# Turning the merge and the feed-forward input in two column halves, in an attention and recurrence block on eight cores

## The chip, the cores and the metric

The kernel runs on the 8 cores of one Trainium2 chip, each with 64 of the 512 tokens as its own; the cores exchange nothing. The time is that of the slowest core in microseconds on the device; a kernel's figure is the median of its runs. Engines: PE (TensorE, with PEld for its weight loads), DVE (VectorE), ACT (ScalarE), POOL (GpSimd) and SP, which here issues the transfers.

## The reference, cut to what matters

One block of width 1024. An input product feeds eight heads of stick-breaking attention and eight heads of a recurrence; the two results are merged by gates, projected, normalised and added to the input; a gated feed-forward network of width 2816 follows. All in float32. The change lies behind the two branches:

```python
merged = (jax.nn.sigmoid(gate_sb) * (o_sb @ w_branch_sb[l])
          + jax.nn.sigmoid(gate_rw) * (o_rw @ w_branch_rw[l]))
h = h + rms_norm(merged @ w_out[l], norm_mix_post[l])
f = rms_norm(h, norm_ffn_pre[l])
f = (jax.nn.silu(f @ w_ffn_gate[l]) * (f @ w_ffn_up[l])) @ w_ffn_down[l]
h = h + rms_norm(f, norm_ffn_post[l])
```

## The kernel before, in words

Each core reads its own 64 tokens and those ahead of them, 528 rows in all. Three stages follow each other.

The first stage makes keys and values for all rows, in 17 units (products in three parts of split precision, line 1157). The second runs the inverses, the chunks of the recurrence and the attention, in an order written out by hand for each engine (`ORDER_PE` and its companions); into it are spread the products for the core's own tokens. The third, the tail, is written in plain sequence and is where the change lies.

From the second stage on every weight of the own tokens is one of 111 *own units*: rows of 128 x 1024 (or 768) that one load of 512 (or 384) KB brings. Unit n is a product of 128 input features with 1024 columns, done in two halves that stand above each other in PSUM: partitions 0 to 63 hold columns 0 to 511 of the 64 tokens, partitions 64 to 127 the columns 512 to 1023 (`own_unit`, line 1220 and after, the products on line 1228). The units come in this order: r and q (0 to 8), the gates, the two branches, `W_OUT` (33 to 40, the projection), `W_FFN` (41 to 88, gate and up in three column pieces q), `W_DOWN` (89 to 110). SP issues their loads in the same order (`load_own`, line 526), each into a buffer of a ring, and ahead of each it waits until the unit that last used the buffer has been done (`own_used`). All loads go through one queue of SP's.

In the tail the engines hand a tile round:

- DVE makes `m0` (gate times attention branch, line 1106), `m1` (gate times recurrence branch, line 1108) and `merged`, their sum (line 1110), each over 128 x 512.
- PE turns `merged` in four 128 x 128 transposes (`turn`, line 1235) into PSUM bank 7, and ACT copies the bank to `mgT` (line 837). Block c of the turned tile holds, for both halves h of the columns, the features of unit k = 4h + c.
- PE does the 8 units of `W_OUT` in the order k = 0 to 7. ACT squares and sums the result (line 832), PE folds the two halves' sums (line 1519), ACT takes the root (line 834), DVE the reciprocal (line 1114).
- DVE makes the feed-forward input `f_in` in `ztok` (line 1122), PE turns it into bank 5, ACT copies it to `fT` (line 841), and PE starts the units of `W_FFN`. The residual (`out_gain`, `out_res`, lines 1124 and 1126) is made behind `f_in`; the sum of its squares is folded after the first four feed-forward units.
- The feed-forward products run piece by piece; the down product follows, with its own sum of squares, and DVE writes the result to `resid` (line 1143). SP stores it in two halves (line 554).

While PE waits in the tail it is given idle products, `keep_clock` (line 1285, ones times a constant, 128 columns, into a bank that nobody reads); `KEEP` has their numbers, six in front of the merge, three behind its turn, three behind the projection, five before the turn of the feed-forward input and three behind it (the entry 11 is not used).

Of the kernel before, what the change touches and what calls it, by code (L numbers as in the profile page):

```python
# [15 lines left out]
P = 128  # L16
# [139 lines left out]

WARM = 128
KEEP = (6, 3, 3, 11, 5, 3)

def upto(steps, kind, n, step):
# [8 lines left out]
def build(nc, xt_in, w_a, w_own, w_ffn2, w_down, decay_up, aaa_up, gate_up, vecs, gains, x_own, kf, kb, out):  # L171
    with ExitStack() as ctx:
# [313 lines left out]
        def cur(k):  # L486
# [2 lines left out]
        rstd = small[0:OWN, 8:8 + HEADS]  # L489

        TAIL_ACT = ["mgT", "out_sq", "out_root", "fT", "f_sq", "f_root", "root_set", "down_sq", "down_root"]
        TAIL_DVE = ["gains", "x_gain", "m0", "m1", "merged", "out_both", "out_rec", "f_in", "out_gain", "out_res", "f_rec",
                    "down_gain", "down_rec", "down_res"]
        TAIL_PE = ["mrg_tp", "out_sum", "f_tp", "f_sum", "down_sum"]

        @block.sync
        def _(sp):
            def load_unit(u):
                if u >= RAW:  # L500
                    sp.wait_ge(w_split, u - RAW + 1)
                sp.dma_start(raw3(u), w_a[u]).then_inc(w_in_raw[u % RAW], 16)

            def load_own(n):
                since = ring[slot_of[n]][0]
                if before[n]:
                    sp.wait_ge(own_used, before[n][-1] + 1)
# [12 lines left out]
                if n < W_FFN + 4 * KT:  # L520
                    src = w_own[n]
                elif n < W_DOWN:
                    src = w_ffn2[n - W_FFN - 4 * KT]
                else:
                    src = w_down[n - W_DOWN]
                sp.dma_start(in_slot(n), src.rearrange("p (h a n) -> p h a n", h=2, a=parts(n))).then_inc(own_in[slot_of[n]], 16)

            sp.dma_start(vcol[:, 0:NVEC], vecs).then_inc(vec_in, 16)
            load_unit(0)
            for k in range(KT):  # L530
                sp.dma_start(xf[:, k, :], xt_in[k]).then_inc(x_in[k], 16)
# [12 lines left out]
            for n in range(early_slots, N_OWN):  # L544
                load_own(n)
                if n == GAINS_AT:

                    sp.wait_ge(own_used, lent_until)
                    for dst, src in ((gain[:, 0, :], gains[0]), (gain[:, 1, :], gains[1]), (gain_last[:], gains[2]),
                                     (resid[:], x_own)):  # L550
                        sp.dma_start(dst, src).then_inc(tail_in, 16)
            sp.wait_ge(tail_dve, TAIL_DVE.index("down_res") + 1)
            for h in range(2):
                sp.dma_start(out[:, 512 * h:512 * h + 512], resid[64 * h:64 * h + 64, :]).then_inc(stored, 16)
            sp.wait_ge(stored, 32)

        @block.gpsimd
        def _(pool):
# [101 lines left out]
        def _(act):  # L660
# [175 lines left out]
            act.wait_ge(tail_pe, TAIL_PE.index("mrg_tp") + 1)  # L836
            s_.activation(mgT[:].rearrange("p c h n -> p (c h n)"), bank(7), ACT.Copy).then_inc(tail_act, 1)
            act.wait_ge(own_used, W_FFN)
            norm_root("out", bank(6))
            act.wait_ge(tail_pe, TAIL_PE.index("f_tp") + 1)  # L840
            s_.activation(fT[:].rearrange("p c h n -> p (c h n)"), bank(5), ACT.Copy).then_inc(tail_act, 1)
# [18 lines left out]
        def _(dve):  # L860
# [244 lines left out]
            dve.wait_ge(own_used, W_RW)  # L1105
            v_.tensor_mul(mrg[0][:], bank(0), gate_t[0][:]).then_inc(tail_dve, 1)
            dve.wait_ge(own_used, W_OUT)
            v_.tensor_mul(mrg[1][:], bank(1), gate_t[1][:]).then_inc(tail_dve, 1)
            dve.wait_ge(tail_dve, TAIL_DVE.index("m1") + 1)
            v_.tensor_add(mrg[0][:], mrg[0][:], mrg[1][:]).then_inc(tail_dve, 1)  # L1110

            def root_of(what, to):
                dve.wait_ge(tail_act, TAIL_ACT.index(f"{what}_root") + 1)
# [8 lines left out]
            v_.scalar_tensor_tensor(ztok[:], ztok[:], small[:, 2:3], x_gain[:], ALU.mult, ALU.add).then_inc(tail_dve, 1)  # L1122
            dve.wait_ge(tail_dve, TAIL_DVE.index("f_in") + 1)
# [22 lines left out]
        def _(pe):  # L1146
# [370 lines left out]
            def fold_sum(what):  # L1517
                pe.wait_ge(tail_act, TAIL_ACT.index(f"{what}_sq") + 1)
                t_.matmul(bank(7, 1), fold, small[:, 0:1], start=True, stop=True).then_inc(tail_pe, 1)

            keep_on(KEEP[0])
            pe.wait_ge(tail_dve, TAIL_DVE.index("merged") + 1)
            turn(mrg[0], 7, 4).then_inc(tail_pe, 1)
            keep_on(KEEP[1])
            pe.wait_ge(tail_act, TAIL_ACT.index("mgT") + 1)
            for k in range(KT):
                own_unit(W_OUT + k, 6, mgT[:, k % 4, k // 4, :], k == 0, k == KT - 1)
            keep_on(KEEP[2])
            fold_sum("out")
            keep_on(KEEP[4])  # L1530
            pe.wait_ge(tail_dve, TAIL_DVE.index("f_in") + 1)
            turn(ztok, 5, 4).then_inc(tail_pe, 1)
            keep_on(KEEP[5])
            pe.wait_ge(tail_act, TAIL_ACT.index("fT") + 1)

            def down(ks):
                for i in ks:
# [7 lines left out]

            for q, w in enumerate(FQ):
                for m in range(2):
                    for k in range(KT):
                        own_unit(W_FFN + (2 * q + m) * KT + k, 3 * m + q, fT[:, k % 4, k // 4, :], k == 0, k == KT - 1)
                        if q == 0 and m == 0 and k == 3:  # L1550
# [87 lines left out]
```

## Time and profile before

| | us |
|---|---|
| runs of the kernel before (3) | 369.75, 371.76, 373.18; median 371.76 |
| the profiled execution | 373.74 |
| its span, on the slowest core (6) | 372.0 |
| spans of the eight cores | 360.5 to 372.0 |

The span goes from the first to the last instruction of one core; 1.74 us of the profiled execution lie outside it. The views below are of core 6, whose mean granted clock was 0.941. A row of the timeline gives start and duration, the engine (SPq is SP's queue), line, operation, the tile written and the tile read, and in brackets how long the engine was idle before it and what ended that. The page's slices are fortieths of the span, 9.3 us each. PEclk and "clock" are the share of the full TensorE clock that was granted.

### The profile page before, as it was taken

To read this page: it belongs to the slowest core of one execution; us is meant where nothing else is said; L and a number is where in the kernel's file an instruction comes from. 1 tells how busy PE (TensorE), PEld (TensorE's weight loads), DVE (VectorE), ACT (ScalarE), POOL (GpSimd) and SP (SyncE) were. 2 spreads that over 40 slices of the span, in tenths; PEclk is the share of its full clock that TensorE was granted. 3 is DMA by queue.
4 is the path that set the end of the run, shared out by engine and by line. 5 is a ranking of instruction groups with operands and counts; after the bars stand their busy time and mean duration, and the time that the engine had idled before them with its cause. 6 is when DMAs were issued, how large, how long until landed. Compare 5 with 4: busy or idle time off the path is not lost.

```text
span 372.0 us, 10134 instructions; the slowest of 8 cores (360.5 to 372.0 us)
## 1 busy us (share of the span) xinstructions
PE 327.0 (88%) x4546; PEld 232.3 (62%) x4546; DVE 194.5 (52%) x318; ACT 129.5 (35%) x204; POOL 57.2 (15%) x74
## 2 busy tenths in 40 slices
PE   6799999999999959969579796987598999999883
PEld 6699999999998845468555654664264443334220
DVE  1989587979788642546789445365344031001001
ACT  3934184655666141043854211333040130101021
POOL 0031415141535521011111001110000000000000
PEclk9899999999999987998989879699699999999988
DMA  7993322222232379960700699447968999999991
GB/s 159 297 301 118 113 59 85 86 61 64 104 101 70 115 205 327 343 206 4 229 4 2 177 256 313 169 123 237 289 218 248 282 312 291 317 314 288 298 390 48
DMA packets 35963, 70.88 MB, mean 191 GB/s; under 512 B 3536, under 2 KB 20048, under 8 KB 35920
## 3 DMA queue, kind: packets, MB, share of 16 engines
q1 hardware_dynamic: 35920, 70.24, 61.2%
q8 instruction: 36, 0.59, 0.7%
q14 instruction: 7, 0.06, 0.1%
HBM read 69.96 MB, written 0.26 MB: 189 GB/s over the span
## 4 chain that ended last, share of the span: by engine, by line
PE 79%; issue 8%; DMA 6%; DVE 3%; ACT 2%; POOL 0%; SPq 0%; DVEq 0%; POOLq 0%; ACTq 0%
PE psum L1157 26%; PE psum L1228 22%; PE psum L1250 16%; DMA own_w_used<-in_w_down 4%; PE psum L1377 2%; DMA w_raw<-in_w_a 2%; PE psum L1437 1%; PE psum L1211 1%; PE psum L1448 1%; DVE h_lo L878 1%; PE psum L1474 1%; PE psum L1202 1%; PE psum L1380 1%; PE psum L1235 1%; PE psum L1285 1%
## 5 line engine op out<-in xcount | busy, mean ns | idle before, releaser
L1157 PE MATMUL psum<-h_hi,w_hi 128*128 128x264 f32 x272 | 58.4, 296 | 5.1 <-DVE h_lo L878 4.5
L1157 PE MATMUL psum<-h_lo,w_hi 128*128 128x264 f32 x272 | 55.9, 287 | 0.0
L1157 PE MATMUL psum<-h_hi,w_lo 128*128 128x264 f32 x272 | 55.8, 287 | 0.0
L1157 PEld LDWEIGHTS psum<-h_hi,w_hi 128*128 128x128 f32 x272 | 43.1, 191 | 8.6 <-DVE w_lo L865 3.8
L1157 PEld LDWEIGHTS psum<-h_lo,w_hi 128*128 128x128 f32 x272 | 42.8, 191 | 0.0
L1157 PEld LDWEIGHTS psum<-h_hi,w_lo 128*128 128x128 f32 x272 | 42.6, 190 | 0.0
L745 ACT ACTIVATE w_inv<-psum 128x512 f32<-128x512 f32 (+1 forms) x25 | 13.9, 554 | 57.1 <-PE psum L1250 56.9
L865 DVE TENSOR_TENSOR w_lo<-w_raw,w_hi 128x1024 fp32r<-128x1024 f32 x17 | 23.2, 1366 | 18.4 <-ACT w_hi L667 18.3
L976 DVE COPY_PREDICATED x_inv<-byte_masks,psum 128x512 f32<-128x512 uint8 (+1 forms) x20 | 13.5, 675 | 30.7 <-PE psum L1250 30.6
L667 ACT ACTIVATE w_hi<-w_raw 128x1024 fp32r<-128x1024 f32 x17 | 17.9, 1056 | 32.8 <-PE psum L1157 26.8
L1250 PE MATMUL psum<-w_inv,xt 64*64 64x64 f32 x576 | 15.3, 239 | 9.1 <-issue 8.2
L981 DVE STREAM_TRANSPOSE xt<-x_inv 64x256 f32<-64x256 f32 (+1 forms) x50 | 20.7, 413 | 0.7
L1250 PEld LDWEIGHTS psum<-x_inv,aab 64*64 64x64 f32 x704 | 14.3, 144 | 9.5 <-issue 3.7
L1250 PEld LDWEIGHTS psum<-w_inv,xt 64*64 64x64 f32 x576 | 11.8, 147 | 12.8 <-issue 6.5
L853 ACT ACTIVATE act_t<-psum 128x512 f32<-128x512 f32 (+1 forms) x3 | 1.7, 562 | 48.2 <-PE psum L1235 48.2
L1250 PE MATMUL psum<-x_inv,aab 64*64 64x64 f32 x704 | 17.7, 236 | 0.2 <-DVE x_inv L976 0.2
L1228 PE MATMUL psum<-own_w_used,h_own 128*64 128x512 f32 x48 | 15.0, 732 | 0.4 <-issue 0.4
L1141 DVE TENSOR_TENSOR z_tok<-psum,gain_last 128x512 f32<-128x512 f32 x1 | 0.7, 692 | 25.8 <-ACT squares L832 25.8
L1228 PE MATMUL psum<-own_w_used,f_t 128*64 128x512 f32 (+1 forms) x68 | 14.0, 544 | 0.0
L923 DVE RECIPROCAL rnorm<-ksq 128x528 f32<-128x528 f32 x4 | 13.8, 3454 | 0.1
L1250 PE MATMUL psum<-sa_st,bh 64*64 64x64 f32 x128 | 6.4, 255 | 8.3 <-issue 7.8
L1250 PEld LDWEIGHTS psum<-sa_st,bh 64*64 64x64 f32 x128 | 4.8, 162 | 12.9 <-issue 12.3
(309 smaller groups left out, 607.3 us busy)
## 6 DMA issues: line engine op xcount, KB each, us to landing
own_w_used<-in_w_own SPq DMA_DIRECT2D x27, 512.0 KB, 9.3
w_raw<-in_w_a SPq DMA_DIRECT2D x17, 512.0 KB, 3.7
own_w_split<-in_w_own SPq DMA_DIRECT2D x12, 512.0 KB, 4.1
own_w_attention<-in_w_own SPq DMA_DIRECT2D x12, 512.0 KB, 9.0
own_w_used<-in_w_down SPq DMA_DIRECT2D x7, 512.0 KB, 12.6
own_w_sums<-in_w_own SPq DMA_DIRECT2D x6, 512.0 KB, 7.5
own_w_used<-in_w_ffn SPq DMA_DIRECT2D x8, 384.0 KB, 9.8
own_w_attention<-in_w_down SPq DMA_DIRECT2D x6, 512.0 KB, 9.9
```

The lines of the kernel that those rows point to most:

```text
L667: s_.activation(w_hi[u % SPL][:], raw[u % RAW][:], ACT.Copy).then_inc(w_hi_done, 1)
L745: s_.activation(ww[:, :, 0:m, :], sides(IB, 0, m), ACT.Copy).then_inc(mix_act, 1)
L865: v_.tensor_sub(w_lo[u % SPL][:], raw[u % RAW][:], w_hi[u % SPL][:].bitcast(F32)).then_inc(w_split, 1)
L878: v_.scalar_tensor_tensor(h_lo[:, k, :], xf[:, k, :], g_k, h_hi[:, k, :].bitcast(F32), ALU.mult, ALU.subtract).then_inc(n_lo, 1)
L923: v_.reciprocal(rnorm[:], ksq[:]).then_inc(prep_dve, 1)
L976: v_.copy_predicated((x_t if j == LAST else xx)[:, :, 0:m, :], mask, sides(IB, 256, m)).then_inc(mix_dve, 1)
L981: ins = v_.transpose(side_of(x_t, head(hd), 1, m), side_of(xx, head(1 - hd), 1, m))
L1157: mm = t_.matmul(o, w[:, k * P:(k + 1) * P], xs[:, k, c0:c1], start=(k == 0 and i == 0), stop=(k == KT - 1 and i == 2))
L1202: mm = t_.matmul(bank(4 + i, HALF), blk, ksq[:, c0:c1], start=True, stop=True)
L1228: mm = t_.matmul(psum[64 * h:64 * h + 64, b, 0:w].rearrange("p (a n) -> p a n", a=parts(n)), lhs, in_slot(n)[:, h], start=first, stop=last)
L1250: mm = t_.matmul(psum[rows(p, hd, moved), bnk + p // 2, o0:o0 + n], w(k, p), m(k, p), start=first, stop=last, skip_group_check=True)
L1377: t_.matmul(psum[64 * i:64 * i + 64, 4, :], h_own[:, n, 1 - i:OWN + 1 - i], w[:, 0:512], start=(n == 0), stop=(n == KT - 1))
```

## The change

It touches the tail and the order in which the tail's weights are loaded.

- `m1`, `merged`, `f_in` are made in two column halves of 256 (`SIDE`), first half one of the product and the sum, then half two. Each half is turned by two transposes (`turn_side`), half one into the bank as before and half two into bank 4, and copied by itself (`keep_side`, 128 x 256).
- Half one of the columns holds the features of units 0, 1, 4, 5, half two those of 2, 3, 6, 7. The units of `W_OUT` and of each group of eight in `W_FFN` are done in this order (`BY_SIDE`), and their weights are loaded in it. PE waits for the second copy only ahead of the fifth unit.
- The result is stored by one transfer of 256 KB instead of two of 128.
- `KEEP` goes from 20 idle products in use to 13.

```diff
-KEEP = (6, 3, 3, 11, 5, 3)
+KEEP = (3, 1, 3, 5, 1)
+SIDE = 256
+BY_SIDE = (0, 1, 4, 5, 2, 3, 6, 7)
...
+            def by_side(n):
+                return n - (n - W_OUT) % KT + BY_SIDE[(n - W_OUT) % KT]
...
-                if n < W_FFN + 4 * KT:
+                if n < W_OUT:
                     src = w_own[n]
+                elif n < W_FFN + 4 * KT:
+                    src = w_own[by_side(n)]
                 elif n < W_DOWN:
-                    src = w_ffn2[n - W_FFN - 4 * KT]
+                    src = w_ffn2[by_side(n) - W_FFN - 4 * KT]
...
-            for h in range(2):
-                sp.dma_start(out[:, 512 * h:512 * h + 512], resid[64 * h:64 * h + 64, :]).then_inc(stored, 16)
-            sp.wait_ge(stored, 32)
+            sp.dma_start(out.rearrange("r (h n) -> h r n", h=2), resid[:]).then_inc(stored, 16)
+            sp.wait_ge(stored, 16)
...
+            def keep_side(t, i, b):
+                s_.activation(t[:, 2 * i:2 * i + 2, :, :].rearrange("p c h n -> p (c h n)"), bank(b, SIDE),
+                              ACT.Copy).then_inc(tail_act, 1)
+
+            for i in range(2):
+                act.wait_ge(tail_pe, TAIL_PE.index(f"mrg_tp{i}") + 1)
+                keep_side(mgT, i, (7, 4)[i])
...
-            v_.tensor_mul(mrg[1][:], bank(1), gate_t[1][:]).then_inc(tail_dve, 1)
-            dve.wait_ge(tail_dve, TAIL_DVE.index("m1") + 1)
-            v_.tensor_add(mrg[0][:], mrg[0][:], mrg[1][:]).then_inc(tail_dve, 1)
+            for i in range(2):
+                c = slice(SIDE * i, SIDE * i + SIDE)
+                v_.tensor_mul(mrg[1][:, c], psum[:, 1, c], gate_t[1][:, c]).then_inc(tail_dve, 1)
+                dve.wait_ge(tail_dve, TAIL_DVE.index(("m1", "m1b")[i]) + 1)
+                v_.tensor_add(mrg[0][:, c], mrg[0][:, c], mrg[1][:, c]).then_inc(tail_dve, 1)
...
+            def turn_side(src, b, i):
+
+                for j in range(2):
+                    mm = t_.transpose(psum[:, b, j * P:(j + 1) * P], src[:, SIDE * i + j * P:SIDE * i + (j + 1) * P], ident)
+                mm.then_inc(tail_pe, 1)
+
             keep_on(KEEP[0])
-            pe.wait_ge(tail_dve, TAIL_DVE.index("merged") + 1)
-            turn(mrg[0], 7, 4).then_inc(tail_pe, 1)
+            pe.wait_ge(tail_dve, TAIL_DVE.index("merged0") + 1)
+            turn_side(mrg[0], 7, 0)
             keep_on(KEEP[1])
-            pe.wait_ge(tail_act, TAIL_ACT.index("mgT") + 1)
-            for k in range(KT):
-                own_unit(W_OUT + k, 6, mgT[:, k % 4, k // 4, :], k == 0, k == KT - 1)
+            pe.wait_ge(tail_dve, TAIL_DVE.index("merged1") + 1)
+            turn_side(mrg[0], 4, 1)
+            for j, k in enumerate(BY_SIDE):
+                if j % 4 == 0:
+                    pe.wait_ge(tail_act, TAIL_ACT.index(f"mgT{j // 4}") + 1)
+                own_unit(W_OUT + j, 6, mgT[:, k % 4, k // 4, :], j == 0, j == KT - 1)
```

The feed-forward input is treated like the merge (its second half through bank 4, one idle product behind its turns).

How the instructions stand, first on DVE from the end of the second stage to the residual (`merge_157` holds m0 and then the sum, `merge_158` m1). Before:

```order
L1106 TENSOR_TENSOR merge_157<-psum,gate_sb 128x512 [waits own_w_used,mix_act]
L1108 TENSOR_TENSOR merge_158<-psum,gate_rw 128x512 [waits own_w_used]
L1110 TENSOR_TENSOR merge_157<-merge_157,merge_158 128x512 [waits tail_dve]
L1120 TENSOR_TENSOR z_tok<-psum,both_gains 128x512 [waits tail_dve,tail_act,own_w_used]
L1114 RECIPROCAL small<-small 128x1 [waits tail_act]
L1122 SCALAR_TENSOR_TENSOR z_tok<-z_tok,small,x_gain 128x512 [waits tail_dve]
L1124 SCALAR_TENSOR_TENSOR merge_158<-psum,small,gain_rows 128x512 [waits tail_dve]
```

And in the changed kernel, whose lines are numbered anew:

```order
L1119 TENSOR_TENSOR merge_157<-psum,gate_sb 128x512 [waits own_w_used,mix_act]
L1123 TENSOR_TENSOR merge_158<-psum,gate_rw 128x256 [waits own_w_used]
L1125 TENSOR_TENSOR merge_157<-merge_157,merge_158 128x256 [waits tail_dve]
L1123 TENSOR_TENSOR merge_158<-psum,gate_rw 128x256
L1125 TENSOR_TENSOR merge_157<-merge_157,merge_158 128x256 [waits tail_dve]
L1135 TENSOR_TENSOR z_tok<-psum,both_gains 128x512 [waits tail_dve,tail_act,own_w_used]
L1129 RECIPROCAL small<-small 128x1 [waits tail_act]
L1139 SCALAR_TENSOR_TENSOR z_tok<-z_tok,small,x_gain 128x256 [waits tail_dve]
L1139 SCALAR_TENSOR_TENSOR z_tok<-z_tok,small,x_gain 128x256
L1142 SCALAR_TENSOR_TENSOR merge_158<-psum,small,gain_rows 128x512 [waits tail_dve]
```

Two steps of the merge have become four and `f_in` two; the step behind `f_in` waits for its second half.

On PE from the last unit of the recurrence branch (`ab_t,y_own`) to the second unit of the projection; `consts,ones` are idle products, `consts,merge_157` turns, `kv_t` and `own_w_attention_191` buffers of the ring. Before:

```order
L1228 MATMUL psum<-ab_t,y_own 64x512 [waits own_w_landed23]
L1285 MATMUL psum<-consts,ones 128x128 x6
L1235 MATMUL psum<-consts,merge_157 128x128 [waits tail_dve]
L1235 MATMUL psum<-consts,merge_157 128x128 x3
L1285 MATMUL psum<-consts,ones 128x128 x3
L1228 MATMUL psum<-kv_t,merged_t 64x512 [waits own_w_landed24,tail_act]
L1228 MATMUL psum<-own_w_attention_191,merged_t 64x512 [waits own_w_landed25]
```

And in the changed kernel:

```order
L1246 MATMUL psum<-ab_t,y_own 64x512 [waits own_w_landed23]
L1303 MATMUL psum<-consts,ones 128x128 x3
L1542 MATMUL psum<-consts,merge_157 128x128 [waits tail_dve]
L1542 MATMUL psum<-consts,merge_157 128x128
L1303 MATMUL psum<-consts,ones 128x128
L1542 MATMUL psum<-consts,merge_157 128x128 [waits tail_dve]
L1542 MATMUL psum<-consts,merge_157 128x128
L1246 MATMUL psum<-kv_t,merged_t 64x512 [waits own_w_landed24,tail_act]
L1246 MATMUL psum<-own_w_attention_191,merged_t 64x512 [waits own_w_landed25]
```

The turns are split in two pairs, each with a wait of its own for DVE, and both pairs stand ahead of the first unit.

## Rows read from the trace of the kernel before

**Rows 1.** The page's slices: DMA engines' busy tenths, bytes moved.

```profile
DMA  7993322222232379960700699447968999999991
GB/s 159 297 301 118 113 59 85 86 61 64 104 101 70 115 205 327 343 206 4 229 4 2 177 256 313 169 123 237 289 218 248 282 312 291 317 314 288 298 390 48
```

**Rows 2.** Windows: length, busy PE, PEld, DVE, ACT, POOL; clock, DMA share, GB/s.

```profile
276.00:282.00 6.00, 5.93 (x88) 2.86 (x84) 1.26 (x6) 0.92 (x3) 0.00 (x0) 1.00 0.43 116
282.00:288.00 6.00, 5.01 (x29) 2.48 (x28) 3.93 (x7) 0.00 (x0) 0.00 (x0) 1.00 1.04 294
288.00:294.00 6.00, 5.98 (x34) 2.77 (x34) 0.11 (x1) 0.60 (x1) 0.00 (x0) 1.00 0.93 263
...
300.00:350.00 50.00, 49.98 (x252) 18.25 (x253) 4.96 (x8) 5.59 (x10) 0.00 (x0) 1.00 1.00 306
350.00:364.00 14.00, 10.91 (x41) 2.56 (x39) 0.00 (x0) 1.98 (x3) 0.00 (x0) 0.88 0.95 337
...
356.00:358.00 2.00, 2.00 (x6) 0.30 (x4) 0.00 (x0) 0.00 (x0) 0.00 (x0) 0.50 1.02 404
```

**Rows 3.** The chain of waits near its end: start, length, what.

```profile
349.50 15.44 DMA own_w_used<-in_w_down
```

**Rows 4.** Timeline of PE from 349 us to the last unit.

```profile
353.66 1.08 PE L1228 MATMUL psum<-own_w_attention,act_t 128*64 128x512 f32 x4 [1.57 <-DMA own_w_attention<-in_w_down]
354.95 3.59 PE L1228 MATMUL psum<-own_w_attention,act_t 128*64 128x512 f32 x8 [0.22 <-DMA own_w_attention<-in_w_down]
...
363.75 1.08 PE L1228 MATMUL psum<-own_w_used,act_t 128*64 128x512 f32 x4 [0.40 <-DMA own_w_used<-in_w_down]
364.99 1.08 PE L1228 MATMUL psum<-own_w_used,act_t 128*64 128x512 f32 x4 [0.15 <-DMA own_w_used<-in_w_down]
```

**Rows 5.** Timeline of SP's queue, issues of loads.

```profile
284.11 2.06 SPq L526 DMA_DIRECT2D own_w_sums<-in_w_own  x3
286.68 0.55 SPq L526 DMA_DIRECT2D ab_t<-in_w_own  x1
290.63 0.55 SPq L526 DMA_DIRECT2D kv_t<-in_w_own  x1
...
324.84 6.73 SPq L526 DMA_DIRECT2D kv_t<-in_w_down  x1
```

**Rows 6.** Timeline of PE, the unit that last read that kv_t buffer.

```profile
318.13 1.03 PE L1228 MATMUL psum<-kv_t,f_t 128*64 128x512 f32 x4
```

**Rows 7.** DMA issues of 324 to 351 us: count, KB, median us to landing.

```profile
own_w_used<-in_w_down SPq DMA_DIRECT2D x5, 512.0 KB, 13.2
```

**Rows 8.** Timeline of the merge, 286 to 290 us.

```profile
286.69 0.69 DVE L1108 TENSOR_TENSOR merge<-psum,gate_rw 128x512 f32<-128x512 f32 x1 [1.95 <-PE psum L1228]
...
288.16 0.42 PEld L1235 LDWEIGHTS psum<-consts,merge 128*128 128x128 f32 x4 [0.18 <-DVE merge L1110]
...
288.86 0.60 ACT L837 ACTIVATE merged_t<-psum 128x512 f32<-128x512 f32 x1 [8.08 <-PE psum L1235]
...
289.51 1.08 PE L1228 MATMUL psum<-kv_t,merged_t 128*64 128x512 f32 x4
```

**Rows 9.** By tile, y_own and z_st: ns min/median/max of steps over 128x256.

```profile
L1098 DVE TENSOR_TENSOR y_own<-p_own,qT x1: 424/424/424, 282.5 to 282.5; 128x256 f32<-128x256 f32 x1
...
L757 ACT ACTIVATE z_st<-psum x1: 383/383/383, 271.4 to 271.4; 128x256 f32<-128x256 f32 x1
```

**Rows 10.** Timeline of the feed-forward input.

```profile
298.29 0.75 DVE L1122 SCALAR_TENSOR_TENSOR z_tok<-z_tok,small,x_gain 128x512 f32<-128x512 f32 x1
...
300.45 3.65 PE L1228 MATMUL psum<-own_w_used,f_t 128*64 128x512 f32 x16
```

**Rows 11.** Timeline of the store's two issues.

```profile
368.55 1.18 SPq L554 DMA_DIRECT2D out<-resid  x2
```

**Rows 12.** DMA issues, the store: count, KB each, median us to landing.

```profile
out<-resid SPq DMA_DIRECT2D x2, 128.0 KB, 2.4
```

**Rows 13.** By tile, w_raw, 0 to 40 us: loads of 512 KB.

```profile
DMA to landing us min/median/max: 3.6/7.7/15.4
```

More of the change, by code:

```diff
@@ L489, in build @@
         rstd = small[0:OWN, 8:8 + HEADS]
-        TAIL_ACT = ["mgT", "out_sq", "out_root", "fT", "f_sq", "f_root", "root_set", "down_sq", "down_root"]
-        TAIL_DVE = ["gains", "x_gain", "m0", "m1", "merged", "out_both", "out_rec", "f_in", "out_gain", "out_res", "f_rec",
+        TAIL_ACT = ["mgT0", "mgT1", "out_sq", "out_root", "fT0", "fT1", "f_sq", "f_root", "root_set", "down_sq", "down_root"]
+        TAIL_DVE = ["gains", "x_gain", "m0", "m1", "merged0", "m1b", "merged1", "out_both", "out_rec", "f_in0", "f_in1", "out_gain", "out_res", "f_rec",
                     "down_gain", "down_rec", "down_res"]
-        TAIL_PE = ["mrg_tp", "out_sum", "f_tp", "f_sum", "down_sum"]
+        TAIL_PE = ["mrg_tp0", "mrg_tp1", "out_sum", "f_tp0", "f_tp1", "f_sum", "down_sum"]
         @block.sync
@@ L834, in norm_root @@
                 s_.activation(small[:, 1:2], bank(7, 1), ACT.Sqrt, bias=small[:, 6:7], scale=1.0 / D).then_inc(tail_act, 1)
-            act.wait_ge(tail_pe, TAIL_PE.index("mrg_tp") + 1)
-            s_.activation(mgT[:].rearrange("p c h n -> p (c h n)"), bank(7), ACT.Copy).then_inc(tail_act, 1)
+            def keep_side(t, i, b):
[4 more added lines that the diff above has]
+                keep_side(mgT, i, (7, 4)[i])
             act.wait_ge(own_used, W_FFN)
             norm_root("out", bank(6))
-            act.wait_ge(tail_pe, TAIL_PE.index("f_tp") + 1)
-            s_.activation(fT[:].rearrange("p c h n -> p (c h n)"), bank(5), ACT.Copy).then_inc(tail_act, 1)
+            for i in range(2):
+                act.wait_ge(tail_pe, TAIL_PE.index(f"f_tp{i}") + 1)
+                keep_side(fT, i, (5, 4)[i])
             act.wait_ge(tail_dve, TAIL_DVE.index("out_res") + 1)
@@ L1107, in _ @@
             dve.wait_ge(own_used, W_OUT)
-            v_.tensor_mul(mrg[1][:], bank(1), gate_t[1][:]).then_inc(tail_dve, 1)
-            dve.wait_ge(tail_dve, TAIL_DVE.index("m1") + 1)
-            v_.tensor_add(mrg[0][:], mrg[0][:], mrg[1][:]).then_inc(tail_dve, 1)
+            for i in range(2):
+                c = slice(SIDE * i, SIDE * i + SIDE)
+                v_.tensor_mul(mrg[1][:, c], psum[:, 1, c], gate_t[1][:, c]).then_inc(tail_dve, 1)
+                dve.wait_ge(tail_dve, TAIL_DVE.index(("m1", "m1b")[i]) + 1)
+                v_.tensor_add(mrg[0][:, c], mrg[0][:, c], mrg[1][:, c]).then_inc(tail_dve, 1)
             def root_of(what, to):
@@ L1121, in _ @@
             root_of("out", 2)
-            v_.scalar_tensor_tensor(ztok[:], ztok[:], small[:, 2:3], x_gain[:], ALU.mult, ALU.add).then_inc(tail_dve, 1)
-            dve.wait_ge(tail_dve, TAIL_DVE.index("f_in") + 1)
+            for i in range(2):
+                c = slice(SIDE * i, SIDE * i + SIDE)
+                v_.scalar_tensor_tensor(ztok[:, c], ztok[:, c], small[:, 2:3], x_gain[:, c], ALU.mult,
+                                        ALU.add).then_inc(tail_dve, 1)
+            dve.wait_ge(tail_dve, TAIL_DVE.index("f_in1") + 1)
             v_.scalar_tensor_tensor(mrg[1][:], bank(6), small[:, 2:3], gain[:, 0, :], ALU.mult, ALU.mult).then_inc(tail_dve, 1)
@@ L1519, in fold_sum @@
                 t_.matmul(bank(7, 1), fold, small[:, 0:1], start=True, stop=True).then_inc(tail_pe, 1)
+            def turn_side(src, b, i):
+                for j in range(2):
+                    mm = t_.transpose(psum[:, b, j * P:(j + 1) * P], src[:, SIDE * i + j * P:SIDE * i + (j + 1) * P], ident)
+                mm.then_inc(tail_pe, 1)
             keep_on(KEEP[0])
-            pe.wait_ge(tail_dve, TAIL_DVE.index("merged") + 1)
-            turn(mrg[0], 7, 4).then_inc(tail_pe, 1)
+            pe.wait_ge(tail_dve, TAIL_DVE.index("merged0") + 1)
+            turn_side(mrg[0], 7, 0)
             keep_on(KEEP[1])
-            pe.wait_ge(tail_act, TAIL_ACT.index("mgT") + 1)
-            for k in range(KT):
-                own_unit(W_OUT + k, 6, mgT[:, k % 4, k // 4, :], k == 0, k == KT - 1)
+            pe.wait_ge(tail_dve, TAIL_DVE.index("merged1") + 1)
[4 more added lines that the diff above has]
+                own_unit(W_OUT + j, 6, mgT[:, k % 4, k // 4, :], j == 0, j == KT - 1)
             keep_on(KEEP[2])
             fold_sum("out")
+            keep_on(KEEP[3])
+            pe.wait_ge(tail_dve, TAIL_DVE.index("f_in0") + 1)
+            turn_side(ztok, 5, 0)
+            pe.wait_ge(tail_dve, TAIL_DVE.index("f_in1") + 1)
+            turn_side(ztok, 4, 1)
             keep_on(KEEP[4])
[L1531 to L1534, printed above, removed]
             def down(ks):
@@ L1547, in _ @@
                 for m in range(2):
-                    for k in range(KT):
-                        own_unit(W_FFN + (2 * q + m) * KT + k, 3 * m + q, fT[:, k % 4, k // 4, :], k == 0, k == KT - 1)
-                        if q == 0 and m == 0 and k == 3:
+                    for j, k in enumerate(BY_SIDE):
+                        if q == 0 and m == 0 and j % 4 == 0:
+                            pe.wait_ge(tail_act, TAIL_ACT.index(f"fT{j // 4}") + 1)
+                        own_unit(W_FFN + (2 * q + m) * KT + j, 3 * m + q, fT[:, k % 4, k // 4, :], j == 0, j == KT - 1)
+                        if q == 0 and m == 0 and j == 3:
                             fold_sum("f")
```

## Prediction

> **What bounds the kernel now.** I first read two of the page's slice rows: from slice 32 on the DMA row stands at 9 without a break, at some 300 GB/s [rows 1]. PE is full there too, so the next view has to separate the two, the busy time by stretch [rows 2]. From 276 to 282 us the DMA engines are idle more than half of the time (share 0.43); from 282 on they are taken (1.04, 0.93, then 1.00 and 0.95). PE is full until 350 us and then is not: 10.91 us of 14. So up to 350 us PE and the stream of weights run side by side, and after it the stream is late.
>
> The chain of waits says the same from its end [rows 3]: the last unit of the down product waits for a load of w_down, and the chain follows that wait back from 364.94 to 349.50 us. PE's own rows in that stretch [rows 4] show units that waited 1.57, 0.22, 0.40 and 0.15 us for DMA. What makes PE earlier at 290 or 300 us must also make the last load land earlier, or PE only waits longer at 350. On that the prediction turns.
>
> What feeds the stream? SP issues a load when a unit has given its buffer back [rows 5]. The three loads at 284.11 and the one at 286.68 us follow the units, (286.68 - 284.11) / 3 = 0.86 us apart, and one load of 512 KB at the 306 GB/s of 300 to 350 us takes 524,288 / 306,000 = 1.71 us. Loads are ordered twice as fast as they are served, and the queue grows. At 324.84 us a single issue, a kv_t load, stands for 6.73 us [rows 5]; PE had last read that buffer at 318.13 us [rows 6], so SP doesn't lack a buffer there: the queue takes no more. The last five loads needed 13.2 us from issue to landing, nearly eight times the 1.71 [rows 7].
>
> **The change part by part.**
>
> *The merge.* Before: the product with the second gate starts at 286.69 us, the four turns at 288.16, ScalarE's copy at 288.86, the first unit at 289.51 [rows 8]. After, by rows of the same kind: a VectorE step over 128x256 took 424 ns, a ScalarE copy of that size 383 ns [rows 9]; between dependent steps lie 0.04 to 0.05 us. First product 286.69 to 287.11, first sum to 287.57, second product to 288.03, second sum to 288.49. PE turns half one at 287.62; its copy starts 0.49 later (0.70 in [rows 8], less half of the 0.42 that four loads of PE took) and ends at 288.49. PE may not go on to the units yet: the second half's turns stand ahead of them, from 288.54 to 288.75. So the first unit starts at 288.75 instead of 289.51: 0.76 us earlier. The second copy ends at 289.41 and is needed behind four units, 4 x 0.86 us, at 292.2: hidden by 2.8 us. The splitting costs VectorE some 0.4 us (four steps of 0.424 for two of 0.692); that is inside the sum.
>
> *The feed-forward input.* Before: from VectorE's start at 298.29 us to the first unit at 300.45 [rows 10] it is 2.16 us. The step over 128x512 took 0.75 us; a half, in the ratio of 424 to 692 ns, about 0.46. Counted on the same clock: half one ends at 298.75, is turned at 298.80 and copied from 299.29 to 299.67; half two ends at 299.25, its turns at 299.51; the one idle product that is left (two loads of 0.105) ends at 299.72. The first unit starts at about 299.72 instead of 300.45: 0.73 us. The residual's steps start 0.2 us later (299.25 for 299.04), and PE asks for what comes of them only behind four units, 3.4 us on: hidden. Together PE is 0.76 + 0.73 = 1.5 us earlier in the feed-forward products.
>
> *Order of the units and of the loads.* Both are permuted alike inside groups of eight; each load keeps its buffer and size, and the loads of w_down their order. Cost zero: four units in place of four others.
>
> *Fewer idle products,* 13 for 20. None was on the path except the one counted above. Where they go PE waits, each time for under half a microsecond by the times above, and the granted clock was 1.00 in all of 276 to 350 us [rows 2], so I take zero. The cover is PE's slack at the end: the waits in [rows 4] are 2.34 us, and the 1.5 are added to them.
>
> *What of the 1.5 us reaches the end.* The first moved instruction is at 286.6 us. The stream was last idle before 282 us and is taken from then on; the bytes are the same, so a load ordered 0.76 or 1.5 us sooner only queues longer. The one stretch with air in it is 288 to 294 us, share 0.93, behind the gap in SP's issues from 286.68 to 290.63: at most 0.07 x 6 = 0.42 us of engine time. The bounds are 0 and 0.42; I take 0.2 us.
>
> *One store.* Two issues of 128 KB stand for 1.18 us in all [rows 11], and each lands 2.4 us after its issue [rows 12], the second 0.58 us behind the first. One store of 256 KB has a single issue; no row shows it alone. As quick as a half it would save all of 0.58; in twice a half's landing time it would lose 2.4 - 0.58 = 1.8. A load of 512 KB landed in 3.6 us at best [rows 13]; a straight line from 128 KB to that gives 2.8, a saving of 0.58 - 0.4 = 0.18. I take 0.15, as the line mixes loads and stores. The Trainium skill ("DMA: Bandwidth & Descriptors", Anatomy of one DMA) fits DMAs issued the other way, from GpSimd, with a fixed 2.0 us and bytes over 436 GB/s: estimated from that page the second 128 KB cost 0.3 us, the store saves 0.28, and 128 KB takes 2.3, to which the trace's 2.4 agrees.
>
> *Sum.* Against the profiled execution, 373.74 us (372.0 of span and 1.74 around it): 373.74 - 0.2 - 0.15 = 373.4. The median of the runs shown, 371.76, lies 1.98 below that execution, so the forecast is 371.4 us.
>
> **The rivals.**
>
> *A. The gain passes through.* If the stream has room, loads ordered earlier land earlier, and all of 1.5 us arrives at the end: 371.76 - 1.5 - 0.15 = 370.1; with the store at its best, 369.7. For it: this same core moved 390 GB/s in the last full slice [rows 1], so 306 is no ceiling of its DMA engines. Against it: an issue that stands for 6.73 us shows that it isn't for want of ordered loads that the rate is 306. The Trainium skill ("HBM Reference", Specifications) gives two cores that share a memory domain 716 GB/s, some 358 each: by that page there are 17% of room over 306 GB/s, and a stream that used them would leave PE as the bound, with A's time. The DMA share of 1.00 at 306 speaks against room, the 390 for a rate that others set; neither settles it.
>
> *B. Slower: the clock falls under the last units.* PE reaches the starved stretch 1.5 us sooner and idles longer in it. In this trace, after a wait of 1.57 us at 353.66 [rows 4], 0.50 of the clock was granted in 356 to 358 us, 1.2 instead of 2.4 GHz [rows 2], and eight products took 3.59 us, 1.8 for a unit of four against 1.08 of the last ones [rows 4]: some 0.7 to 0.8 us more. If the half clock lies on the last two units, the first, from 363.75, ends at 365.55, holds the second up by 0.56 against 364.99, and that loses 0.8 itself: 371.4 + 1.4 = 372.8, slower than before. It decides when the granted clock is 0.50 from 363 us on. Against it: in this trace the clock had recovered by then, and a fall before that is hidden by the next load.
>
> *C. The halves don't overlap.* PE runs its queue in order; if the second half's turns or the copies come later than worked out, the units start as before. The end is that of the forecast without its 0.2: 371.6. For it: the margins above are 0.05 to 0.2 us. The time can't tell it from the forecast, only the starts of the units can.
>
> **How the numbers follow.** Chances: forecast 0.66, A 0.14, B 0.11, C 0.09. No case reaches 1% (3.7 us, about what a measurement of this kernel can tell from no change): A ends 1.6 to 2.0 below 371.76, B 1.1 above. Only scatter carries the time across: three runs of the kernel before lie 3.4 us apart. I give A a quarter, the forecast and C some 7% of their chance to come out below 368.0 (0.035 + 0.05), B an eighth and the rest 5% above 375.5 (0.015 + 0.04): faster 0.09, within 1% 0.86, slower 0.05. The range goes from A's best less a microsecond of that scatter, 368.8, to B's time with the same added, 373.8.
>
> **What would show it.** Right: counted from the start of the second gate's product, the first merge unit 0.7 to 0.8 us and the first feed-forward unit 1.4 to 1.6 us earlier; PE's first wait for w_down earlier by the same; the stream without a gap from there to its end, and its end earlier by less than 0.5 us; a store that lands in 2.6 to 3.0 us. Wrong: a last load that lands over 1 us earlier at the same bytes (A), a granted clock of 0.50 on the last two units (B), units that start as before (C), or a PE that doesn't wait for w_down at all.

## The result, and the profile after

The changed kernel took 375.02 us (median of 4 runs, 372.96 to 376.6), the kernel before 371.15 (4 runs, 369.75 to 373.18): a ratio of 1.0105, with a 95% interval of 1.006 to 1.0151. It is 3.9 us slower, by the interval 2.2 to 5.6. The prediction had said 371.4 us and no difference of 1%; it was wrong, and by the term that it had worked out last. Here and below a ratio leaves out executions in a slower state, in which the cores of a die show a lower clock whatever the kernel, so it can differ a little from the quotient of two medians.

The page's slices of the changed kernel, its slowest core:

```profile
DMA  7993313222231389951500999238969999999950
GB/s 174 300 297 106 112 59 113 59 67 87 76 113 59 116 238 304 333 211 52 180 4 3 284 266 343 72 123 261 311 175 294 304 312 322 340 266 317 337 221 28
```

The stream is as full as in [rows 1], but the end isn't: there the last slice alone was nearly empty (1), here a slice and a half are (5 and 0, at 28 GB/s). The windows show what is in them (columns as in [rows 2]):

```profile
282.00:288.00 6.00, 5.75 (x32) 2.59 (x30) 1.61 (x4) 0.77 (x2) 0.00 (x0) 1.00 1.00 295
288.00:294.00 6.00, 6.00 (x33) 2.51 (x30) 0.40 (x1) 0.71 (x3) 0.00 (x0) 1.00 0.99 299
294.00:340.00 46.00, 46.00 (x238) 17.80 (x239) 7.16 (x13) 6.21 (x12) 0.00 (x0) 1.00 0.98 311
340.00:350.00 10.00, 8.76 (x40) 2.46 (x38) 0.00 (x0) 0.00 (x0) 0.00 (x0) 1.00 1.00 313
350.00:358.00 8.00, 7.05 (x31) 1.67 (x27) 0.00 (x0) 1.98 (x3) 0.00 (x0) 1.00 0.97 394
358.00:360.00 2.00, 1.04 (x6) 0.20 (x4) 0.00 (x0) 0.00 (x0) 0.00 (x0) 1.00 0.01 4
...
364.00:369.00 5.00, 0.00 (x0) 0.00 (x0) 0.00 (x0) 0.00 (x0) 0.00 (x0) 0.50 0.13 38
```

From 282 to 358 us the DMA share is 0.97 to 1.00, and the granted clock 1.00 to the last unit. Then come five microseconds in which no engine computes and the DMA engines are busy to 0.13. That is 2 of 16, and 38 GB/s: the store.

The merge and the feed-forward input, by the timeline, answer to [rows 8, 10]:

```profile
283.59 0.42 DVE L1123 TENSOR_TENSOR merge<-psum,gate_rw 128x256 f32<-128x256 f32 x1 [1.95 <-PE psum L1246]
...
284.53 0.44 PE L1542 MATMUL psum<-consts,merge 128*128 128x128 f32 x2
...
285.00 0.38 ACT L844 ACTIVATE merged_t<-psum 128x256 f32<-128x256 f32 x1 [7.33 <-PE psum L1542]
285.32 0.44 PE L1542 MATMUL psum<-consts,merge 128*128 128x128 f32 x2
285.69 1.08 PE L1246 MATMUL psum<-kv_t,merged_t 128*64 128x512 f32 x4
...
294.48 0.88 DVE L1139 SCALAR_TENSOR_TENSOR z_tok<-z_tok,small,x_gain 128x256 f32<-128x256 f32 x2
...
296.00 3.65 PE L1246 MATMUL psum<-own_w_used,f_t 128*64 128x512 f32 x16
```

The first unit starts 2.10 us behind the second gate's product instead of 2.82, and the feed-forward products 1.52 us behind VectorE's step instead of 2.16. The halves do what they were made for. At the end of the program, the chain's last wait, and of the timeline the last unit and the store's issue, answer to [rows 3, 4, 11]:

```profile
343.77 15.34 DMA own_w_used<-in_w_down
```

```profile
359.15 1.08 PE L1246 MATMUL psum<-own_w_used,act_t 128*64 128x512 f32 x4 [0.96 <-DMA own_w_used<-in_w_down]
...
362.71 0.66 SPq L560 DMA_DIRECT2D out<-resid  x1
```

The last unit still waits for its load of w_down, for longer (0.96 us for 0.15 in [rows 4]). The store is issued once instead of twice. What SP then waits for is the row that decides, in the waits of SP from 355 us on, first of the changed kernel and then of the one before:

```profile
SPq L174 <- DMA out<-resid: 7.4, 1, 7.4
```

```profile
SPq L172 <- DMA out<-resid: 1.8, 1, 1.8
```

Two halves landed 2.4 us behind their issues [rows 12]; the whole needs 0.66 + 7.4 = 8.1 us, more than three times that.

A single profile tells little of the microseconds between: from the second gate's product to the last VectorE step the eight cores of the changed kernel's profile take 76.8 to 81.4 us, those of the one before 79.7 to 82.9. So the stretches of every run below stand in one table, each the mean of the eight cores' timelines. M, F and L are counted from the start of the second gate's (first) product; L goes to the start of that step; D is the store's first issue to the end of that core's span, which the views give to 0.1 us.

| kernel | M: first merge unit | F: fifth feed-forward unit | L: last VectorE step | D: store |
|---|---|---|---|---|
| before | 2.81 | 17.65 | 81.16 | 3.39 |
| after | 2.10 | 16.31 | 79.25 | 8.45 |
| e1 | 2.10 | 16.31 | 79.90 | 3.37 |
| e2 | 2.82 | 17.66 | 79.56 | 8.45 |
| e3 | 2.10 | 16.31 | 79.52 | 2.45 |
| e4 | 5.08 | 19.30 | 79.63 | 3.39 |
| e5 | 2.82 | 17.65 | 80.70 | 2.44 |
| e6 | 12.23 | 26.48 | 89.44 | 3.37 |
| e7 | 2.82 | 17.65 | 81.78 | 3.14 |
| e8 | 2.10 | 16.31 | 79.75 | 6.29 |
| e9 | 2.10 | 16.31 | 79.61 | 3.39 |
| e10 | 2.10 | 16.31 | 78.66 | 2.46 |
| e11 | 2.82 | 17.66 | 79.19 | 2.43 |
| e12 | 2.10 | 16.31 | 78.96 | 4.49 |

After against before: D is 8.45 - 3.39 = 5.06 us longer, M 0.71 and F 1.34 earlier. L reads 1.9 us earlier, but the kernel before with nothing but the one store (e2) has 79.56 as well, without the halves; that column alone can't weigh a microsecond. The same holds of the last load of w_down: it lands 78.3 us behind the gate's product before and 76.4 after, but 76.6 in e2.

### The profile page after: what moved, and what is told of

It is laid out like the page before. It is cut to its first block, busy times and chain, and to the rows that moved or that the text cites. A ratio compares the mean times of both kernels' runs of the same rounds, so it can differ in the third digit from the quotient of the medians.

```text
span 371.2 us, 10112 instructions; the slowest of 8 cores (360.7 to 371.2 us)
## 1 busy us (share of the span) xinstructions
PE 323.1 (87%) x4532; PEld 227.4 (61%) x4532; DVE 194.7 (52%) x321; ACT 129.8 (35%) x206; POOL 56.8 (15%) x74
## 4 chain that ended last, share of the span: by engine, by line
PE 79%; issue 8%; DMA 6%; DVE 3%; ACT 2%; POOL 0%; SPq 0%; DVEq 0%; POOLq 0%; ACTq 0%
PE psum L1175 26%; PE psum L1246 22%; PE psum L1268 16%; DMA own_w_used<-in_w_down 4%; PE psum L1395 2%; DMA w_raw<-in_w_a 1%; PE psum L1229 1%; DVE h_lo L891 1%; PE psum L1466 1%; PE psum L1455 1%; PE psum L1492 1%; PE psum L1398 1%; PE psum L1220 1%; DVE x_sq L896 1%; PE psum L1469 1%
## 5 line engine op out<-in xcount | busy, mean ns | idle before, releaser
L1246 PE MATMUL psum<-own_w_used,h_own 128*64 128x512 f32 x48 | 16.7, 809 | 0.8 <-issue 0.8
```

The costliest lines, as they stand in the source:

```text
L1246: mm = t_.matmul(psum[64 * h:64 * h + 64, b, 0:w].rearrange("p (a n) -> p a n", a=parts(n)), lhs, in_slot(n)[:, h], start=first, stop=last)
```

## Experiments

Two questions were open: is the store all of the loss, and where did the 1.34 us that PE gained go? For the second, the theory S, that the stream of weights sets the end and PE only waits longer for it, stands against the prediction's rival A, that what PE gains arrives at the end. The runs came in three groups of four, e1 to e4, e5 to e8 and e9 to e12, each on one chip, and each ratio is against the kernel before on that chip.

**e1: the change with the two stores of before.**

```diff
-            sp.dma_start(out.rearrange("r (h n) -> h r n", h=2), resid[:]).then_inc(stored, 16)
-            sp.wait_ge(stored, 16)
+            for h in range(2):
+                sp.dma_start(out[:, 512 * h:512 * h + 512], resid[64 * h:64 * h + 64, :]).then_inc(stored, 16)
+            sp.wait_ge(stored, 32)
```

 Then this kernel is 5.0 us under the changed one, about 370.0 us, and the end of the span comes 3.4 us after the first issue. Rival L (the store is not the cause, the loads in another order land later): this kernel stays within 1 us of the changed one, near 375. On the halves: if the 1.5 us of PE's earlier start are hidden by the stream of weights (theory S, the forecast), it is 0 to 0.4 us under the kernel before; if they pass through (theory P) it is 1.3 to 2 us under it.

**e2: the kernel before with the one store**, the same lines the other way.

> The kernel before with the single store alone. Theory K: 5.0 us over the kernel before, about 376.2 us, the end of the span 8.4 us after the store's issue, a DMA share of 2 / 16 = 0.13 in that stretch. Rival L: within 1 us of the kernel before.

Measured: e1 370.4 us against 369.33, ratio 1.002 (0.9998 to 1.0042); e2 374.38, ratio 1.0139 (1.011 to 1.0169), which is 5.05 us, as much as D says (5.06). The store's issue of e2 by the timeline, SP's wait for it, and a window inside that wait:

```profile
364.86 0.67 SPq L553 DMA_DIRECT2D out<-resid  x1
```

```profile
SPq L172 <- DMA out<-resid: 7.4, 1, 7.4
```

```profile
366.00:372.00 6.00, 0.00 (x0) 0.00 (x0) 0.00 (x0) 0.00 (x0) 0.00 (x0) 0.56 0.13 40
```

The rows are those of the changed kernel, 0.13 and 7.4. So the store carries the whole loss, and the halves alone bring no gain that can be told: the lower end of e1's interval, 0.9998, is less than 0.1 us under the kernel before.

**e3: the change with one store whose pattern starts with 128 rows.** The output is held as 128 x 512 and its halves are put side by side after the launch, in e5, e10 and e11 too; the same bytes leave in one transfer.

```diff
-            sp.dma_start(out.rearrange("r (h n) -> h r n", h=2), resid[:]).then_inc(stored, 16)
+            sp.dma_start(out[:, :], resid[:]).then_inc(stored, 16)
...
-    out = nc.dram_tensor("out", (OWN, D), F32, kind="ExternalOutput").ap()
+    out = nc.dram_tensor("out", (P, 512), F32, kind="ExternalOutput").ap()
```

> The changed kernel with one store of the same 256 KB into an output that is held as 128 rows of 512, in the order of the tile's partitions (the two column halves are put side by side after the launch). Theory K (the pattern of the store, not its size): it spreads over 16 engines, lands 2.6 to 3.0 us after its issue, and the kernel is near the one with two stores, 0 to 0.4 us under it. Rival Z (one store of 256 KB is slow by its size): the end stays 8 us behind the issue and the time near 375 us.

Measured: 368.64 us, ratio 0.9981 (0.9962 to 1.0). Its issue by the timeline, its landing by the tile's view, and a window behind its issue:

```profile
365.14 0.35 SPq L560 DMA_DIRECT2D out<-resid  x1
```

```profile
DMA to landing us min/median/max: 2.0/2.0/2.0
```

```profile
366.00:367.00 1.00, 0.00 (x0) 0.00 (x0) 0.00 (x0) 0.00 (x0) 0.00 (x0) 0.50 0.66 256
```

One store of 256 KB is thus not dear in itself. It lands in 2.0 us with an issue of 0.35, quicker than one of the halves (2.4), if the destination isn't split in two. What costs is the split, not the size.

**e4: e1 with 19 idle products ahead of the turns instead of 3**, `KEEP = (19, 1, 3, 5, 1)`: PE is made late on purpose.

> The changed kernel with two stores and 16 more idle products ahead of the first turn of the merge, two recorded products of 0.12 us each, 3.8 us in all, less the 0.3 us that PE waits there anyway: PE is 3.5 us later from the merge on. Theory S (the stream of weights sets the end): within 0.7 us of the kernel with two stores. Theory P (PE's start sets the end): 3.5 us over it.

Measured: 370.01 us, ratio 1.0019 (0.9992 to 1.0045), e1's within 0.0001. PE by the timeline, and the second gate's product between:

```profile
287.43 4.51 PE L1304 MATMUL psum<-consts,ones 128*128 128x128 f32 x38
...
292.63 1.08 PE L1247 MATMUL psum<-kv_t,merged_t 128*64 128x512 f32 x4
```

```profile
287.55 0.42 DVE L1124 TENSOR_TENSOR merge<-psum,gate_rw 128x256 f32<-128x256 f32 x1 [1.95 <-PE psum L1247]
```

The first unit starts 292.63 - 287.55 = 5.08 us behind the product, in the mean 5.08 - 2.10 = 2.98 us later than in e1 (3.5 had been expected), and the end doesn't notice: L is 79.63 for 79.90. Where the delay goes can be read too, in means of the eight cores: behind the gate's product PE waits 3.3 us in all for loads in e1 and 1.3 in e4, and the last load of w_down lands 76.9 us behind that product in e1 and 76.8 in e4. Three microseconds lost by PE cost nothing here, so 1.3 gained can bring nothing. That is S, and A falls for a chip with the full clock.

**e5: the kernel before with the flat store of e3.**

> The kernel before with one store of 256 KB into an output held as 128 rows of 512: nothing of the halves, the order or the idle products. In e3 this store ended 2.45 us after its issue, the two stores 3.4. Theory S (halves hidden behind the stream of weights): 0.9 us under the kernel before, 0.25%, as e3 within 0.2%. Theory P (the halves give 1.3 us): slower than e3 against the kernel before by 0.35%, that is at 1.000 to 1.002.

**e6: e1 with 51 idle products**, `KEEP = (51, 1, 3, 5, 1)`.

> As e4_late_turn, with 48 more idle products ahead of the first turn instead of 16: the first merge unit 12.6 us after the second gate's product (e1: 2.1, e4: 5.1; 0.236 us for a product). On the one core of e4 that had no wait for DMA left, PE needed 72.9 us from the first merge unit to the last step on VectorE. With the stream as the bound until PE has used up its slack, this kernel needs 12.6 + 72.9 = 85.5 us from the second gate's product to that step, against 79.9 in e1: 5.6 us over e1, and hardly a wait for DMA is left. Rival: the slack is larger than that (the stream slows PE elsewhere) and the time stays within 2 us of e1.

Measured: e5 370.88 us against 372.42, ratio 0.9979 (0.9952 to 1.0006); e6 380.24, ratio 1.0214 (1.0161 to 1.0266). For e6 an L of 85.5 us was expected, 72.9 of them from the first merge unit on, as on a core of e4; L came to 89.44, and from that unit on it is 89.44 - 12.23 = 77.2 us, in e5 80.70 - 2.82 = 77.9. The reason is the clock: the chip of this group granted less of it. The window of 300 to 340 us of e5, and the same window of e11, the same kernel on the third chip:

```profile
300.00:340.00 40.00, 40.00 (x186) 14.07 (x183) 3.78 (x6) 4.47 (x7) 0.00 (x0) 0.91 0.99 309
```

```profile
300.00:340.00 40.00, 40.00 (x206) 14.95 (x206) 4.40 (x7) 4.48 (x7) 0.00 (x0) 1.00 1.01 326
```

PE has no gap in either, but does 186 products' records in e5 where e11 has 206. On the eight cores of e5, e7 and e8 the window's clock was 0.87 to 0.91 and in e6 0.92 to 0.94; in e1 to e4 and e9 to e12 it was 1.00, and in the two kernels profiled first too [rows 2]. What PE waits for from 300 us on shows what it means, e5 first, then e11:

```profile
PE psum L1518 <- ACT squares L831: 0.8, 1, 0.8
PE psum L1227 <- ACT act_t L852: 0.6, 1, 0.6
```

```profile
PE psum L1227 <- DMA own_w_used<-in_w_down: 2.1, 2, 1.2
```

In e5 PE waits for no load at all, on none of the eight cores, and in e6 neither: it is itself the bound, and there is no slack for e6's delay to vanish in. The first unit of e6 starts 12.23 - 2.82 = 9.41 us later than e5's; the halves, which e6 has and e5 hasn't, take part of that back, and its fifth feed-forward unit is 26.48 - 17.65 = 8.83 later. L is 89.44 - 80.70 = 8.74 later, so nearly all of the delay reaches the end. The slack of e4 belongs to the full clock.

**e7: the two stores of before from two queues,** SP's and ScalarE's, issued at once.

```diff
-            for h in range(2):
-                sp.dma_start(out[:, 512 * h:512 * h + 512], resid[64 * h:64 * h + 64, :]).then_inc(stored, 16)
+            sp.dma_start(out[:, 0:512], resid[0:64, :]).then_inc(stored, 16)
...
             norm_root("down", bank(0))
+            act.wait_ge(tail_dve, TAIL_DVE.index("down_res") + 1)
+            s_.dma_start(out[:, 512:1024], resid[64:128, :]).then_inc(stored, 16)
```

> The kernel before with its two stores issued at the same time, one from SP and one from ACT. Theory K says that 64 rows each spread over 16 engines, so only the stagger of the issues goes: the end comes 2.8 us after the first issue instead of 3.4, 0.6 us under the kernel before (0.16%, at the limit of what five rounds can tell).

Measured: 371.19 us, ratio 0.9987 (0.9956 to 1.0017): no difference. D is 3.14 us, where 2.8 was expected. The two issues by the DMA view:

```profile
out<-resid SPq DMA_DIRECT2D x1, 128.0 KB, 2.4
out<-resid ACTq DMA_DIRECT2D x1, 128.0 KB, 2.8
```

Issued together, the one on ScalarE's queue takes 0.4 us longer to land than SP's; whether by going together or by its queue wasn't tried. So of the second issue's 0.58 us only 0.25 come back.

**e8 and e12: the change with the store in 4 and in 8 blocks of rows.** The output is held as 4 blocks of 33 rows (8 of 17), of which 32 (16) are written and the last is left out, so that the blocks stay apart, and the result is put together after the launch; the rest of the program is that of the changed kernel.

```diff
-            sp.dma_start(out.rearrange("r (h n) -> h r n", h=2), resid[:]).then_inc(stored, 16)
+            sp.dma_start(out[:, 0:32, :], resid[:]).then_inc(stored, 16)
...
-    out = nc.dram_tensor("out", (OWN, D), F32, kind="ExternalOutput").ap()
+    out = nc.dram_tensor("out", (4, 33, 512), F32, kind="ExternalOutput").ap()
```

> The changed kernel with its one store into an output of four blocks of 32 rows, with a row between the blocks that isn't written, so that the pattern keeps a slowest dimension of 4 (the blocks are put together after the launch). Theory K: four DMA engines, DMA share 4 / 16 = 0.25, and by the 7.9 us from issue to landing on 2 engines and 2.0 on 16, about 1.2 + 13.5 / 4 = 4.6 us from issue to landing. Rival W (it is the write to rows of the reference's order that is slow, not the number of engines): 2.0 us as in e3.

> As e8 with eight blocks of 16 rows, so that the slowest dimension is 8. In e8 (4) the end came 6.29 us after the issue, with 2 it was 8.45, with the undivided pattern 2.45. Theory K: eight engines, DMA share 0.5 while the store moves, the end about 5 us after the issue if what e8 took is a fixed part and 17 us divided by the engines (8.45 - 6.29 = 2.16 = x (1/2 - 1/4), x = 8.6, fixed 4.1, 4.1 + 8.6 / 8 = 5.2). Rival W: under 3 us.

Measured, one execution each: 372.72 us on the second chip and 370.31 on the third; what counts is D, 6.29 and 4.49 us. A landing of 4.6 us had been expected of e8, and it took 0.69 of issue and 5.1 of wait, 5.8; for e12 a D of 5.2 had been expected. The clock of the chip doesn't matter to D: the flat store has 2.45 in e3 and 2.44 in e5. The DMA share while the store's data moves, of e8 and of e12:

```profile
366.00:370.00 4.00, 0.00 (x0) 0.00 (x0) 0.00 (x0) 0.00 (x0) 0.00 (x0) 0.69 0.24 63
```

```profile
365.50:367.50 2.00, 0.00 (x0) 0.00 (x0) 0.00 (x0) 0.00 (x0) 0.00 (x0) 0.50 0.48 111
```

The packets of the store in the DMA view, of the changed kernel, of e8, of e12, of e3, and of the kernel before:

```profile
DMA packets 130, 0.26 MB, mean 22 GB/s; under 512 B 2, under 2 KB 2, under 8 KB 130
```

```profile
DMA packets 132, 0.26 MB, mean 16 GB/s; under 512 B 4, under 2 KB 4, under 8 KB 132
```

```profile
DMA packets 136, 0.26 MB, mean 20 GB/s; under 512 B 8, under 2 KB 8, under 8 KB 136
```

```profile
DMA packets 144, 0.26 MB, mean 87 GB/s; under 512 B 16, under 2 KB 16, under 8 KB 144
```

```profile
DMA packets 160, 0.26 MB, mean 66 GB/s; under 512 B 32, under 2 KB 32, under 8 KB 160
```

Each has 128 packets of data, one for each row of 2 KB, and beside them small ones: 2 for 2 blocks, 4 for 4, 8 for 8, 16 for 128 rows in one piece, and 32 for two stores of 64 rows, 16 each. With the DMA shares (0.13 is 2 of 16 in the changed kernel, and 0.24 and 0.48 stand near 4 and 8 of 16) the reading is that a store is carried by as many DMA engines as its destination's first dimension counts, up to 16, and that each engine ends its part with a small packet. The Trainium skill says the same ("DMA: Bandwidth & Descriptors", Why a DMA increments its semaphore by 16 and not by 1): the slowest dimension that isn't 1 is looked at in both patterns, and the largest number up to 16 that divides both is the number of engines used. For 128 rows on the one side and `h r n` with h of 2 on the other that gives 2, and the trace agrees with its 0.13 and its two packets.

The price by engines, for the same 256 KB and issue to end: 8.45 us with 2, 6.29 with 4, 4.49 with 8, 2.45 with 16. It falls by about 2 us with each doubling, not by half; 4 and 8 are from one execution each. The order in which the rows lie isn't the cause: inside their blocks those of e8 and e12 lie end to end, as in e3, and they still take longer.

**e9, e10, e11: e1, e3 and e5 once more on a third chip**, to take the halves and the store apart where both kernels have the same clock.

> The kernel of e1 once more, beside e10 and e11. In e1 to e4 the granted clock of all cores was 1.00 in the feed-forward products, PE waited for loads, and the halves gave nothing; in e5 to e8 it was 0.87 to 0.91, and PE had hardly a wait for loads left. Theory C: which of the two binds hangs on the clock that the chip grants. If it is 1.00 here, this kernel is within 0.3% of the kernel before and PE waits for w_down. If it is near 0.9, PE binds, the 1.3 us of the halves reach the end, and it is 0.35% under the kernel before (ratio 0.9965).

> The kernel of e3 once more. At a clock of 1.00: 0.9 us under the kernel before by the store alone, ratio 0.9975, and equal to e11 within 0.2%. At a clock near 0.9: 0.9 + 1.3 = 2.2 us under the kernel before, ratio 0.994, and 1.3 us under e11.

> The kernel of e5 once more (the kernel before with the flat store, no halves): 0.9 us under the kernel before at either clock, ratio 0.9975.

Measured: e9 369.55 us against 369.64, ratio 0.9989 (0.9963 to 1.0015); e10 367.69, 0.9965 (0.9935 to 0.9995); e11 368.51, 0.9979 (0.9949 to 1.0009). All eight cores were granted 1.00 in 300 to 340 us, so the case of the full clock applies. The halves make no difference that can be told, neither with two stores (e9, 0.9989) nor with a flat one (e10 against e11, 0.0014 apart inside intervals of 0.003 to either side); L is 78.66 and 79.19.

The version that comes out below both kernels is the flat store, with the halves (e3, e10) or without (e5, e11): four ratios from 0.9965 to 0.9981, some 1 us, as D has it (3.39 - 2.45 = 0.94). Only e10's interval lies wholly below 1. It hands out the result in another order of rows, which whoever reads it must take over.

## Why the prediction was wrong

*The step that failed is "One store".* It took a saving of 0.15 us and bounds from a saving of 0.58 to a loss of 1.8, and it measured a loss of 5.06. Both its bounds and its straight line went by bytes: a half's 2.4 us, twice that, a load of 512 KB in 3.6. All of those transfers begin with 64 or 128 rows; for the half stores the trace showed it, had it been asked, in 32 small packets of the two. The new pattern begins with 2, none of the rows that it went by had such a pattern, and the step carried the prices of transfers on 16 engines over to one on 2. That this one sends its bytes at 38 GB/s instead of 256 (e3's window) isn't inside any ratio of sizes. Without that loss the range would have held: e1 and e9, the change with the two stores, have medians of 370.4 and 369.55 us. With it the forecast of 371.4 would be 5.06 + 0.15 higher, 376.6 us, the upper end of the changed kernel's runs; their median of 375.02 lies 1.6 lower, and four runs to a side, with a loss of 2.2 to 5.6 us, can't tell scatter from anything else in that.

*The merge* was forecast 0.76 us earlier and is 0.71; *the feed-forward input* 0.73, and is 1.34 - 0.71 = 0.63. There the idle product ahead of the first unit starts at 295.58 and its weight loads stand for 0.30 us, where two loads of 0.105 had been counted; that this is the missing 0.1 is argued, not tried.

*Order of the units, fewer idle products: nothing.* That agrees: e1 and e9, which have all of the change but the store, stand at 1.002 and 0.9989, and the granted clock of the changed kernel stayed at 1.00 from 282 to 360 us with the fewer products.

*What reaches the end: 0.2 of 1.5 us.* e4 shows the mechanism for the full clock, by taking 3 us away without loss, and e1 and e9 bound the gain to what a measurement can't tell from none. Whether it is 0.2 or 0 stays open. It also holds for the full clock only, which the prediction didn't say: at 0.87 to 0.94 PE waits for hardly any load. How much of the 1.34 us the halves would bring there wasn't timed as a pair; L of e5 and e8 (80.70 and 79.75, one execution each) points to some 1 us, but e7, without the halves like e5, has 81.78, so one execution differs from the next by as much.

*The rivals.* A, the gain passes through: refuted at the full clock by e1 and e4, and what e6 shows at the lower one is its mechanism, with a loss in place of a gain. The sign listed for it, a last load over 1 us earlier, did appear (78.3 to 76.4 us), but in e2 without the halves as well, so it tells nothing of them. B, the clock under the last units: not in the changed kernel, where all eight cores were granted 1.00 in their last two units. It does exist: in e11, the kernel before with a flat store, core 7 was granted 0.50 there, and its last two units took 3.57 us where units on the full clock take 1.08 each.

```profile
357.59 3.57 PE L1227 MATMUL psum<-own_w_used,act_t 128*64 128x512 f32 x8 [1.16 <-DMA own_w_used<-in_w_down]
```

```profile
358.00:360.00 2.00, 2.00 (x6) 0.43 (x4) 0.00 (x0) 0.00 (x0) 0.00 (x0) 0.50 0.01 4
```

In e2, e3, e11 and e12, with the halves and without, one or two of the eight cores had less than 1.00 in their last two units. C, the halves don't overlap, is refuted by the columns M and F. The slower side was thus looked for in the clock, while it came from a transfer that the prediction had taken to be cheap.

*The scatter.* Of the signs listed beforehand, PE's first wait for w_down "earlier by the same" could not be read: it spreads over 3.5 us among the cores of the profile before and over 4.4 in that of the changed kernel.

## What to carry to other kernels

Before two transfers are merged into one, read the outermost dimension of the new pattern on both sides: a dimension of 2 in front put 256 KB on 2 of 16 DMA engines and cost 5 us at the one place where nothing hides it. The price of a transfer that no row shows must not be interpolated by bytes from transfers of another pattern. And a few microseconds of idle work put ahead of the engine in question (e4) show in one variant whether it has slack, on a chip whose granted clock has been read first.

## What was not expected of the hardware

- The chips of these runs differ in the clock that they granted to the same work: all of it (2.4 GHz) in 300 to 340 us on the chips of e1 to e4 and e9 to e12, 0.87 to 0.94 of it on all eight cores of that of e5 to e8. The mean granted clock of whole executions of the kernel before says the same, with medians of 0.956 and 0.955 there (29 executions each) and 0.941 here (23). The lower figures are mixtures: on the core of e5 shown above, 316 to 318 us have 1.00 and 308 to 310 us 0.81. At the lower clock the bound of this kernel's tail passes from the stream to PE, and e4's slack is gone.
- A store of 128 rows of 2 KB to a flat output needs a shorter issue (0.35 us) and lands sooner (2.0 us) than half as many rows placed in rows of 4 KB (0.54 us and 2.4, e7).
- While the share of the DMA engines is near 1.00 they moved 311 GB/s in 294 to 340 us and 394 in 350 to 358, so a full share is no sign of a fixed rate.
